# A two-layer transformer step in fp32 pieces: the last activation tile of a down-projection chunk in blocks, slab and x splits in other places

## The edit

The chunk's last activation tile is left by VectorE after its first two blocks (5, for product 2, and 3, for product 3). `tail_high` (ScalarE), `tail_block` and `tail_low` (VectorE) then make its five blocks one by one in the order of `TAIL`, between the adds and weight splits of the first pair, and each of the products 2 to 6 waits, before its last inner tile, for its own block. For all tiles, the up result is no longer copied to `work_c` with the factor `rstd`; `rstd` is multiplied into the silu result, and the product reads PSUM directly. On GpSimd the low pieces of the next two slabs come after the weight sums of pairs 1 and 2 instead of between those of pair 0; on ScalarE the second of these slabs is rounded at p = 7. In layer 0's last chunk, x is split after products 2 and 5 instead of 0 and 1.

```diff
@@ -249,6 +249,9 @@
     dlo_made = sem("dlo_made")
     d_done = sem("d_done")
     x_added = sem("x_added")
+    tail_new = sem("tail_new")
+    tail_hi = sem("tail_hi")
+    tail_lo = sem("tail_lo")
     x_gained = sem("x_gained")
     y_made = sem("y_made")
     y_made_pool = sem("y_made_pool")
@@ -380,6 +383,14 @@
         chunk = max(c for c in range(len(CHUNKS)) if CHUNK0[c] <= j)
         i, odd = divmod(j - CHUNK0[chunk], 2)
         return CHUNK0[chunk] + odd * (CHUNKS[chunk] // 2) + i
+
+    def tail(layer, chunk):
+
+        return (layer * len(CHUNKS) + chunk) * 5
+
+
+
+    TAIL = ((5, 4), (3, 2), (6, 5), (4, 3), (7, 6))
 
     def d_pair(layer, chunk, m):
 
@@ -649,14 +660,12 @@
                         second()
                     low(gu_slab(layer) + t, t % 2)
                 third()
-                for t in nxt[0:1]:
-                    low(gu_slab(layer) + t, t % 2)
                 fourth()
-                for t in nxt[1:2]:
-                    low(gu_slab(layer) + t, t % 2)
                 for m in range(1, OUT_PAIRS):
                     for made in sums(chunk, m):
                         made()
+                    for t in nxt[m - 1:m]:
+                        low(gu_slab(layer) + t, t % 2)
                     if chunk == len(CHUNKS) - 1:
                         for n in range(2 * m - 2, 2 * m):
                             add_square(2 * layer + 2, n)
@@ -940,8 +949,10 @@
                     elif r == 6:
                         pe.wait_ge(x_added, pair * PRODUCTS + 5)
                     for k in range(kts):
-                        if m == 0 and r in (0, 2):
-                            pe.wait_ge(flo_made, layer * FT + CHUNK0[chunk] + 2 * k + (1 if r == 0 else 2))
+                        if m == 0 and r == 0:
+                            pe.wait_ge(flo_made, layer * FT + CHUNK0[chunk] + 2 * k + 1)
+                        if m == 0 and r > 1 and k == kts - 1:
+                            pe.wait_ge(tail_lo, tail(layer, chunk) + r - 1)
                         hi, lo = (w[:, n % RING, k * P:(k + 1) * P] for w in (d_hi, d_lo))
                         for q, (w, a) in enumerate(((hi, f_hi), (hi, f_lo), (lo, f_hi))):
                             mm = pe.matmul(bank, w, a[:, f, k, :], start=(k == 0 and q == 0 and r in (0, 1, 3)),
@@ -1190,16 +1201,23 @@
                     factor(attn_use(layer, ATTNS))
                 act.wait_ge(gated, n)
                 act.activation(work_b[:, 0, :], work_a[:, 0, :], ACT.Silu).then_inc(silu_made, 1)
-                if more:
-                    high(j * 2 + (sg + 3), 1)
-                act.wait_ge(prod_made, n)
                 chunk = max(c for c in range(len(CHUNKS)) if CHUNK0[c] <= j)
                 i, odd = divmod(j - CHUNK0[chunk], 2)
+                if j == CHUNK0[chunk] + CHUNKS[chunk] - 1:
+                    return
+                high(j * 2 + (sg + 3), 1)
+                act.wait_ge(prod_made, n - chunk - layer * len(CHUNKS))
                 if i == 0 and not odd:
                     at_least(act, d_done, d_pair(layer, chunk, 0) * PRODUCTS)
                 own = slice(2, PRODUCTS) if odd else slice(0, 2)
                 src = f_new[:, 3:8, :] if odd else f_new[:, 0:2, :]
                 act.activation(f_hi[:, own, i, :], src, ACT.Copy).then_inc(fhi_made, 1)
+
+            def tail_high(chunk, b):
+
+                src, own = TAIL[b]
+                act.wait_ge(tail_new, tail(layer, chunk) + b + 1)
+                act.activation(f_hi[:, own, CHUNKS[chunk] // 2 - 1, :], f_new[:, src, :], ACT.Copy)                     .then_inc(tail_hi, 1)
 
             def d_high(chunk, p):
 
@@ -1236,9 +1254,15 @@
                     gate_up(j)
                 if chunk == len(CHUNKS) - 1:
                     act.preload_act_table_set("natural_log_exp_and_others")
+                tail_high(chunk, 0)
+                tail_high(chunk, 1)
                 for p in range(CHUNK_PRODUCTS):
                     if p + RING < CHUNK_PRODUCTS:
                         d_high(chunk, p + RING)
+                    if p < 3:
+                        tail_high(chunk, p + 2)
+                    if p == PRODUCTS and (chunk < len(CHUNKS) - 1 or layer < DEPTH - 1):
+                        high(sg + 2 * (CHUNK0[chunk] + count) + 1, 1)
                     m, r = divmod(p, PRODUCTS)
                     if chunk == len(CHUNKS) - 1:
                         if r == 6:
@@ -1489,17 +1513,29 @@
                 n = layer * FT + 1
                 chunk = max(c for c in range(len(CHUNKS)) if CHUNK0[c] <= j)
                 i, odd = divmod(j - CHUNK0[chunk], 2)
+                if i == 0 and not odd and chunk + layer:
+                    dve.wait_ge(d_done, d_pair(layer, chunk, 0) * PRODUCTS)
                 tile_out(j * 2 + sg, 0, [(work_a[:, 0, :], slice(0, P), None)]).then_inc(gated, 1)
                 dve.drain()
                 dve.sem_inc(acc_free, 1)
-                tile_out(j * 2 + (sg + 1), 1, [(work_c[:, 0, :], slice(0, P), None)])
+                dve.wait_ge(silu_made, j + n)
+                dve.tensor_tensor(work_b[:, 0, :], work_b[:, 0, :], rstd[:, :], ALU.mult)
+                dve.drain()
+                dve.wait_ge(slab_done, j * 2 + (sg + 2))
+                new = lambda c0, c1: f_new[:, c0:c1, :]
+                if j == CHUNK0[chunk] + CHUNKS[chunk] - 1:
+                    dve.tensor_tensor(f_new[:, 4, :], acc[:, 1, 1, 0:HALF], work_b[:, 0, HALF:], ALU.mult)
+                    dve.drain()
+                    dve.tensor_tensor(f_new[:, 5, :], f_new[:, 4, :], f_new[:, 1, :], ALU.subtract)                         .then_inc(tail_new, 1)
+                    dve.tensor_tensor(f_new[:, 3, :], acc[:, 1, 0, 0:HALF], work_b[:, 0, 0:HALF], ALU.mult)                         .then_inc(tail_new, 1)
+                    dve.drain()
+                    dve.sem_inc(acc_free, 1)
+                    dve.sem_inc(flo_made, 1)
+                    return
+                prod = f_new[:, 3:5, :] if odd else f_new[:, 0:3:2, :]
+                dve.tensor_tensor(prod, acc[:, 1, :, 0:HALF], halves(work_b[:, 0, :]), ALU.mult)
                 dve.drain()
                 dve.sem_inc(acc_free, 1)
-                dve.wait_ge(silu_made, j + n)
-                new = lambda c0, c1: f_new[:, c0:c1, :]
-                prod = f_new[:, 3:5, :] if odd else f_new[:, 0:3:2, :]
-                dve.tensor_tensor(prod, halves(work_c[:, 0, :]), halves(work_b[:, 0, :]), ALU.mult)
-                dve.drain()
                 if odd:
                     own, src = slice(2, PRODUCTS), new(3, 8)
                     dve.tensor_tensor(new(5, 7), new(4, 5).to_broadcast([P, 2, HALF]), new(1, 3), ALU.subtract)
@@ -1508,9 +1544,20 @@
                 else:
                     own, src = slice(0, 2), new(0, 2)
                     dve.tensor_tensor(new(1, 2), new(2, 3), new(0, 1), ALU.subtract).then_inc(prod_made, 1)
-                dve.wait_ge(fhi_made, j + n)
-                dve.tensor_tensor(f_lo[:, own, i, :], src, f_hi[:, own, i, :].bitcast(F32), ALU.subtract) \
-                    .then_inc(flo_made, 1)
+                dve.wait_ge(fhi_made, j + n - chunk - layer * len(CHUNKS))
+                dve.tensor_tensor(f_lo[:, own, i, :], src, f_hi[:, own, i, :].bitcast(F32), ALU.subtract)                     .then_inc(flo_made, 1)
+
+            def tail_block(chunk, b):
+
+                out, one, two = (6, 4, 2) if b == 2 else (7, 3, 5)
+                dve.tensor_tensor(f_new[:, out, :], f_new[:, one, :], f_new[:, two, :], ALU.subtract)                     .then_inc(tail_new, 2 if b == 2 else 1)
+
+            def tail_low(chunk, b):
+                src, own = TAIL[b]
+                at = CHUNKS[chunk] // 2 - 1
+                dve.wait_ge(tail_hi, tail(layer, chunk) + b + 1)
+                dve.tensor_tensor(f_lo[:, own, at, :], f_new[:, src, :], f_hi[:, own, at, :].bitcast(F32),
+                                  ALU.subtract).then_inc(tail_lo, 1)
 
             def d_low(chunk, p):
                 m, r = divmod(p, PRODUCTS)
@@ -1535,13 +1582,24 @@
                         for p in range(RING):
                             d_low(chunk, p)
                     gate_up(j)
+                tail_low(chunk, 0)
                 for p in range(CHUNK_PRODUCTS):
+                    m, r = divmod(p, PRODUCTS)
                     d_add(chunk, p)
+                    if p == 0:
+                        tail_low(chunk, 1)
+                        tail_block(chunk, 2)
+                    elif p == 1:
+                        tail_low(chunk, 2)
+                    elif p == 2:
+                        tail_low(chunk, 3)
+                        tail_block(chunk, 4)
+                    elif p == 3:
+                        tail_low(chunk, 4)
                     if p + RING < CHUNK_PRODUCTS:
                         d_low(chunk, p + RING)
-                    m, r = divmod(p, PRODUCTS)
```

(4 more changed lines are left out.)

## The program it belongs to

```python
D_MODEL = 1024
D_FF = 2816          # -(-8 * D_MODEL // (3 * 256)) * 256
DEPTH = 2

def finish_layer(x, o_mix, qm, mk, mv, w_out, g_ffn, w_gate_up, w_down):
    ...
    x = x + o @ w_out
    gate, up = jnp.split(rmsnorm(x, g_ffn) @ w_gate_up, 2, axis=-1)
    return x + (jax.nn.silu(gate) * up) @ w_down
```

## The kernel as it stood

| | |
|---|---|
| median of three runs | 1553.12 us |
| profiled execution, its own time | 1553.64 us |
| its span in the profile | 1550.9 us |
| TensorE matmuls busy | 1449.6 us (93%) |
| TensorE weight loads busy (beside the matmuls) | 1369.6 us (88%) |
| VectorE busy | 940.7 us (61%) |
| ScalarE busy | 643.9 us (42%) |
| GpSimd busy | 548.4 us (35%) |
| share of TensorE in the chain that ended last | 78% |
| mean granted TensorE clock | 0.988 |

### Profiler output for the unedited kernel

How to read it: one execution, slowest core, us unless ns; L and a number is a source line. 1 busy time by engine, 2 the same in 40 slices (tenths; PEclk the granted TensorE clock), 3 DMA queues, 4 the chain that set the end, 5 groups by cost and what they waited for, 6 DMA issues and landing times.

```text
span 1550.9 us, 26678 instructions
## 1 busy us (share of the span) xinstructions
PE 1449.6 (93%) x10199; PEld 1369.6 (88%) x10199; DVE 940.7 (61%) x1421; ACT 643.9 (42%) x1174; POOL 548.4 (35%) x299
## 2 busy tenths in 40 slices
PE   5899999899989998999789999988998999899996
PEld 5788888699989998999788888868998999899996
DVE  6678777633574557455867666664246645754577
ACT  5454444433332333233435776674323323322343
POOL 1512121144443453245541211112544344434435
PEclk9999999999999999999999999999999999999998
DMA  6213433122322232123221222211222223222212
GB/s 252 74 56 116 132 104 104 43 68 88 107 60 74 81 108 89 48 81 108 62 70 33 83 82 88 83 57 42 82 82 79 85 81 109 62 75 82 95 55 88
DMA packets 49427, 130.53 MB, mean 84 GB/s; under 512 B 5532, under 2 KB 11676, under 8 KB 49216
## 3 DMA queue, kind: packets, MB, share of 16 engines
q1 hardware_dynamic: 44688, 121.23, 24.1%
q10 hardware_dynamic: 4656, 8.21, 1.4%
HBM read 118.85 MB, written 10.57 MB: 83 GB/s over the span
## 4 chain that ended last, share of the span: by engine, by line
PE 78%; DVE 8%; ACT 4%; issue 4%; DMA 2%; DVEq 1%; ACTq 1%; SPq 1%; POOL 0%; POOLq 0%
PE acc L681 52%; PE score L947 9%; PE out_ps L793 4%; PE out_ps L947 4%; PE score L751 3%; PE turned L947 2%; PE turned L765 2%; DVE work_c L1340 2%; DMA w_raw<-in_w_in 1%; DVE d_lo L1520 1%; ACT w_hi L983 1%; PE out_ps L804 1%; DVE work_a L1344 1%; DVE work_a L1337 1%; DVE qz L1313 1%
## 5 line engine op out<-in xcount | busy, mean ns | idle before, releaser
L554 POOL TENSOR_TENSOR w_lo<-w_raw,w_hi 128x1024 fp32r<-128x1024 f32 x142 | 359.2, 2530 | 700.3 <-ACT w_hi L983 700.1
L681 PE MATMUL acc<-xg_hi,w_hi 128*128 128x288 f32 x2048 | 463.4, 308 | 0.8 <-POOL w_lo L554 0.8
L681 PE MATMUL acc<-xg_hi,w_lo 128*128 128x288 f32 x2048 | 438.7, 296 | 0.0
L681 PE MATMUL acc<-xg_lo,w_hi 128*128 128x288 f32 x2048 | 437.8, 295 | 0.0
L681 PEld LDWEIGHTS acc<-xg_hi,w_hi 128*128 128x128 f32 x2048 | 332.2, 189 | 21.0 <-issue 13.5
L681 PEld LDWEIGHTS acc<-xg_hi,w_lo 128*128 128x128 f32 x2048 | 329.6, 189 | 0.0
L681 PEld LDWEIGHTS acc<-xg_lo,w_hi 128*128 128x128 f32 x2048 | 329.3, 188 | 0.0
L983 ACT ACTIVATE w_hi<-w_raw 128x1024 fp32r<-128x1024 f32 x146 | 154.7, 1060 | 310.8 <-PE acc L681 297.5
L1311 DVE TENSOR_TENSOR work_c<-acc,rstd 128x576 f32<-128x576 f32 x44 | 33.3, 758 | 212.6 <-PE acc L681 212.6
L947 PE MATMUL score<-f_hi,d_hi 128*128 128x288 f32 x352 | 108.5, 308 | 38.0 <-issue 32.4
L1202 ACT ACTIVATE f_hi<-f_new 128x576 fp32r<-128x576 f32 (+1 forms) x44 | 46.0, 1046 | 157.9 <-DVE f_new L1507 89.8
(11 more groups left out here) (174 smaller groups left out, 2519.9 us busy)
## 6 DMA issues: line engine op xcount, KB each, us to landing
w_raw<-in_w_gu SPq DMA_DIRECT2D x88, 512.0 KB, 3.2
w_raw<-in_w_in SPq DMA_DIRECT2D x40, 512.0 KB, 5.9
w_raw<-in_w_out SPq DMA_DIRECT2D x16, 512.0 KB, 3.2
d_raw<-in_w_dn SPq DMA_DIRECT2D x16, 512.0 KB, 3.6
d_raw<-in_w_dn SPq DMA_DIRECT2D x32, 256.0 KB, 2.7
out_k_o<-kb ACTq DMA_DIRECT2D x12, 288.0 KB, 5.4
out_v_o<-vf_z ACTq DMA_DIRECT2D x12, 288.0 KB, 6.9
kb<-in_ck SPq DMA_DIRECT2D x12, 256.0 KB, 2.7
```

Source lines behind the costliest of these rows:

```text
L554: pool.tensor_tensor(w_lo[par][:, 0:cols], raw(s, par, cols), w_hi[par][:, 0:cols].bitcast(F32), ALU.subtract).then_inc(wlo_made, 1)
L681: mm = pe.matmul(acc[:, tpar, h, 0:c1 - c0], w[par][:, k * P:(k + 1) * P], a[:, c0:c1], start=first and n == 0, stop=last and n == 2)
```

## Expected

At each chunk's start TensorE was taken as bound by the VectorE, ScalarE, VectorE chain making the last activation tile; everything else unchanged is TensorE-paced. 40 - 7 - 4 + 3 = 32 us gained, giving 1520 us, range 1510 to 1532.

## Timing with the edit

New time over old: 0.9847, so faster.

The changed kernel takes 1532.28 us (median of four runs, 1530.70 to 1533.26). The kernel before, run beside it and in the earlier runs, has a median of 1555.97 us. The ratio is 0.9847 (95% interval 0.9816 to 0.9879): the change makes the kernel faster by 1.5%, or 23.7 us, which is real but under the 2% from which a change is called faster here, and so falls under "the same". The profiled execution took 1533.26 us, with a span of 1531.5 us against 1550.9 us before. The profiled executions are 20.4 us apart (1553.64 and 1533.26); the kernel before varies by more than the 3.3 us between the two figures (1551.96 to 1559.63).

A forecast was written before the change was run, and what follows sets the result against it.

The forecast's parts named there:

- The stall and the slow restart go, 40 us: Start of six down-projection chunks: 32.4 us of waits for the last activation tile and about 8 us of slow restart vanish.
- the 3 us that the prediction reckoned with: Chain to the add product 2 awaits: 1.8 us plus ScalarE's copy, under 3 us, covered by products 0 and 1.
- The other blocks pace products 3 to 6, 7 us back: First pair: remaining tail blocks, between VectorE's adds and weight splits, pace products 3 to 6; 1.2 us lost a chunk.
- The moved slab passes cost 4 us: Second and third pairs, five chunks: moved GpSimd passes and one ScalarE pass fall among weight sums and splits; 4 us lost.
- the strongest way to a slower kernel at 1565 us: GpSimd slab passes beside running pairs slow VectorE's weight splits; every product waits some 0.35 us; chance of slower 0.02.
- The x splits, spread out, bring 3 us: Layer 0's last chunk: splits at products 2 and 5 remove waits for ScalarE; 3 us of 6.6 lost, half at most.

## Looking back

### Why the prediction was right in direction and wrong in size

The main cause of the gain is the end of the stall in front of product 2 of each chunk's first pair, with the half-clock restart behind it: the stretches from a chunk's first down matmul to its first product 3 fell by 39.5 us over the six chunks, from 66.7 to 27.2. The main cause of its shortfall is GpSimd's slab passes in their new places: with both cut to 8 of 1024 columns the kernel took 1518.31 us instead of 1532.28.

The forecast was 1520 us (1510 to 1532); the kernel took 1532.28 us, just past the range. The forecast gave 0.95 to "faster" and 0.03 to "the same", and the gain of 1.5% is under the 2% that "faster" asks for. Its sum was 32 us, and the down projections gained 21.0. Point by point:

- *The stall and the slow restart go, 40 us.* Right: 39.5 us up to the first product 3, and 3.6 us more behind it, where the kernel before was still slow in four of the six chunks, 43.1 in all. In the second chunk the chain from the tail's first product to the add that product 2 awaits took 2.45 us, under the 3 us that the prediction reckoned with. In the kernel before, TensorE's granted clock was 0.50 in the 3.2 us behind a stall (1.2 GHz) and 1.00 in an undisturbed stretch. No run separates the blocks from the other shortening, the copy of the up result that is gone: in the kernel before it took the first 0.9 us of the chain of 8.5 us from the slab's last matmul to that add.
- *The other blocks pace products 3 to 6, 7 us back.* Right in kind and nearly in size: against TensorE's own pace the stretches behind the first product 3 lost 8.7 us (2.0 us in each chunk of three inner tiles, 1.2 in each of four). They grew by only 5.1 us, because the restart had cost 3.6 there before. With this work cut to 8 columns in four chunks, these stretches fell to the pace of TensorE in three (11.2 us) and nearly in the fourth (8.6 us for 8.4).
- *The moved slab passes cost 4 us.* This is the step that failed. Cutting both GpSimd passes took 14.9 us out of the down projections. In four chunks outside layer 0's last, the stretches behind pair 0's had grown by 12.45 us; in layer 0's last one, with the x splits where they were, they had grown by 5.3 us (35.6 to 40.9). The prediction sized the term as some delay among the weight sums and splits, 0.8 us a chunk. But before the change VectorE was busy for 9.8 of the 11.2 us of a pair, and for 7.96 of 8.4 in the chunks of three inner tiles. A pass of 2.86 us in such a pair took more from it than it had to spare: a weight split of 0.68 us took 2.35 us beside one, and the pair became 12.4 us with VectorE busy for 11.3. The danger was named, as the strongest way to a slower kernel at 1565 us, 45 us above the forecast; the term was 10.9 to 14.1 us too low, a quarter to a third of that.
- *The x splits, spread out, bring 3 us.* Right in direction, low in size: with them back at products 0 and 1 that chunk's down projection took 4.7 us more. One wait of TensorE grew to 4.1 us there, and 1.5 of the 4.7 us are the half clock behind it; the rest, 3.2 us, is close to the forecast.
- The sum: 43.1 - 8.7 - 18.1 + 4.7 = 21.0 us, as the stretches show. 18.1 is 12.45 and 5.3 from above and 0.4 in layer 1's last chunk, which has no following slab. That 0.4 is in this one profiled execution: every other variant of the changed kernel has that chunk back at the time before. The 5.3 and the 4.7 both hold the 1.5 us of half clock, which neither the kernel before nor the changed one has. (The cut of the passes gives 14.9 rather than 18.1 because there the x splits already stand in their new places, and because passes of 0.5 to 0.7 us are left.)

With the passes cut, the down projections took 262.5 us for 298.4 before the change. That is about 36 us less, and the forecast without its term for the passes was 36 as well. So one term was mis-sized, and the others were right together; each by itself was off by up to 3 us, which in part cancelled.

Was it right to move the passes at all? With them back in their old places and all else kept, the kernel took 1528.75 us against 1532.28, with intervals that overlap, and its down projections took 6.6 us less than with the move. There the pass slows the tail's first low piece from 0.44 to 2.27 us, which costs 1.5 to 1.8 us at each of five starts. The move saved that, at a price of 2 to 4 us a chunk in the pairs.

ScalarE's moved pass had no part in it: cut to 8 columns, in one run, it left the down projections at 277.1 us for 277.4. Nor were the weight sums late: where the trace was followed, the next one began 0.63 us after the pass had ended, and had waited for VectorE's split, and GpSimd has 0% of the chain that ended last. The Trainium skill, page "SBUF — State Buffer", section "SBUF: two separate sides", calls the port pair that VectorE and GpSimd share "an exclusive lock, not a bandwidth split", which the operation that starts first holds to its end, and says that a VectorE operation with two SBUF inputs comes under it against a GpSimd operation that reads SBUF. The traces agree: a split that started 1.05 us into a pass of 2.86 us ended 0.54 us after it, nearly the 0.68 us that it takes alone, while adds with one operand in PSUM took 0.45 us beside the same pass as elsewhere. The same holds over the whole trace of the changed kernel. The multiplication by `rstd`, with both inputs in SBUF, took 0.76 us in the 4 cases with no GpSimd work beside it and 0.93 to 2.48 us in the other 40; the product of the same 576 columns that reads PSUM took 0.76 us in all 38, and the 168 adds took 0.44 to 0.46 us, 86 of them beside GpSimd work.

What stays open is TensorE's clock in layer 0's last chunk. With the block work cut it fell to a granted 0.66 behind a wait of 1.85 us and cost 3.0 us in that chunk, while the changed kernel kept its full clock behind waits of 1.85 and 1.97 us.

### What to carry to other kernels

When work of GpSimd is moved out of a stall into a running loop, price it in VectorE's time: see how long VectorE's operations with both inputs in SBUF take beside such a pass (here 2.35 us for 0.68), add the difference to VectorE's busy time per iteration, and compare it with the iteration (here 9.8 of 11.2 us before the move, and 7.96 of 8.4 in the shorter chunks). That sum, 11.5 us, warns but is not a forecast: the iteration came out at 12.4 us. An engine at seven eighths of the pace setter's time has room for small operations, but not for being held up for 1.7 us more.

To find the stage that pays, cut the loop at one instruction that occurs once an iteration, in both traces, and compare stretch by stretch. A change that removes a few long waits can make many short ones (here 31, none over 2.0 us), and most of their price can come from another part of the change.

### What the runs showed of the hardware

- Beside a GpSimd pass of 2.4 to 2.9 us, VectorE operations with two SBUF inputs wait nearly until its end: 0.44 became 2.27 us for 288 columns, 0.68 became 2.35 us for 512. Adds from PSUM kept their 0.45 us. The factor `rstd` multiplied into `work_b` in SBUF takes 1.96 us on average, and the product read straight from PSUM 0.76 us, both of 576 columns; alone, the multiplication takes 0.76 us too. It costs nothing here: it is done while TensorE works on the up slab, and the time between two down projections of a layer is 102.2 us before and after.
- After TensorE had been idle for 5.5 us, its next 3.2 us ran at half the clock and did the work of 1.6 us. A stop of this length is dearer than it looks in the list of waits. After a stop of 3.5 us, in layer 1's last chunk, the next two stretches of 2.4 and 2.5 us had granted clocks of 0.71 and 0.59. After waits of 1.85 us the clock stayed at 1.00 in the changed kernel and fell, in the variant with the block work cut, to 0.66 on average over the next 5 us.
- Of GpSimd operations on 8 columns, the first of a row took 0.5 to 0.7 us by the profile, and most of those that followed at once 0.2 us.
